# An encoder trunk on one core: transposes of the normed X moved into the memory slab ahead of them, two head transposes moved later, a convolution subtraction moved behind four copies

**Profile.** The page is one execution under the profiler, slowest core; times in us unless marked ns, Lnnn a source line. Parts: engine busy times, 40 slices in busy tenths (PEclk is TensorE's granted clock), DMA queues, the critical chain, the costliest instruction groups (busy, mean ns, idle before and its releaser), DMA issues.

```text
span 1630.6 us, 22692 instructions
## 1 busy us (share of the span) xinstructions
PE 1614.5 (99%) x8505; PEld 1378.7 (85%) x8505; DVE 1264.6 (78%) x1068; ACT 1035.8 (64%) x908; POOL 61.1 (4%) x58
## 2 busy tenths in 40 slices
PE   9999999999999999999999999999999999999997
PEld 7998989998887798888888888888888888888886
DVE  7876655554567764799888888888888888888897
ACT  6443444544356544677777777777777777777775
POOL 1000000000000101100000000000000000000100
PEclk9999999999999999999999999999999999999999
DMA  9644535555554354799999999999979999999993
GB/s 360 211 149 155 173 112 181 181 184 200 160 189 146 130 214 167 286 391 378 380 394 369 378 401 368 371 387 368 382 293 359 389 371 363 398 379 379 389 412 151
DMA packets 226635, 474.72 MB, mean 291 GB/s; under 512 B 8040, under 2 KB 53312, under 8 KB 226576
## 3 DMA queue, kind: packets, MB, share of 16 engines
q1 hardware_dynamic: 222016, 459.05, 77.1%
q0 software_dynamic: 3104, 10.66, 1.8%
q10 hardware_dynamic: 1456, 4.20, 0.6%
HBM read 466.01 MB, written 7.87 MB: 291 GB/s over the span
## 4 chain that ended last, share of the span: by engine, by line
PE 92%; DVE 4%; ACT 1%; issue 1%; DMA 1%; SPq 1%; POOL 0%; POOLq 0%; ACTq 0%; DVEq 0%
PE ps L2452 37%; PE ps L2475 18%; PE ps L1943 15%; PE ps L1909 9%; PE ps L2226 4%; PE ps L1929 3%; DVE w_lo L402 2%; PE ps L2460 1%; PE ps L2119 1%; PE ps L2139 1%; ACT w_hi L398 1%; DMA raw<-in_ev_w_in 1%; PE ps L2252 0%; PE ps L2073 0%; PE ps L2440 0%
## 5 line engine op out<-in xcount | busy, mean ns | idle before, releaser
L402 DVE TENSOR_TENSOR w_lo<-raw,w_hi 128x2048 fp32r<-128x2048 f32 x429 | 977.0, 2290 | 219.3 <-ACT w_hi L398 218.0
L398 ACT ACTIVATE w_hi<-raw 128x2048 fp32r<-128x2048 f32 x429 | 822.0, 1918 | 288.8 <-PE ps L2452 107.4
L2452 PE MATMUL ps<-w_hi,e_hi 128*128 128x512 f32 x896 | 355.2, 396 | 0.9 <-DVE w_lo L402 0.8
L2452 PE MATMUL ps<-w_hi,e_lo 128*128 128x512 f32 x896 | 349.6, 390 | 0.0
L2452 PE MATMUL ps<-w_lo,e_hi 128*128 128x512 f32 x896 | 349.0, 390 | 0.0
L2452 PEld LDWEIGHTS ps<-w_hi,e_hi 128*128 128x128 f32 x896 | 168.4, 188 | 38.2 <-DVE w_lo L402 3.1
L2452 PEld LDWEIGHTS ps<-w_hi,e_lo 128*128 128x128 f32 x896 | 168.2, 188 | 36.0
L2452 PEld LDWEIGHTS ps<-w_lo,e_hi 128*128 128x128 f32 x896 | 168.4, 188 | 33.2
L2475 PE MATMUL ps<-w_hi,at_hi 128*128 128x512 f32 x448 | 175.9, 393 | 0.3 <-DVE w_lo L402 0.3
L2475 PE MATMUL ps<-w_hi,at_lo 128*128 128x512 f32 x448 | 174.5, 389 | 0.0
L2475 PE MATMUL ps<-w_lo,at_hi 128*128 128x512 f32 x448 | 174.5, 389 | 0.0
(11 more groups left out here) (372 smaller groups left out, 1724.7 us busy)
## 6 DMA issues: line engine op xcount, KB each, us to landing
raw<-in_moe_w_up SPq DMA_DIRECT2D x112, 1024.0 KB, 7.4
raw<-in_moe_w_gate SPq DMA_DIRECT2D x110, 1024.0 KB, 7.1
raw<-in_moe_w_down SPq DMA_DIRECT2D x110, 1024.0 KB, 6.9
raw<-in_xa_wkv SPq DMA_DIRECT2D x16, 1024.0 KB, 5.1
raw<-in_ev_w_in SPq DMA_DIRECT2D x12, 1024.0 KB, 11.9
raw<-in_od_w_in SPq DMA_DIRECT2D x12, 1024.0 KB, 5.0
raw<-in_ffd_w_gate SPq DMA_DIRECT2D x11, 1024.0 KB, 5.1
raw<-in_ffd_w_up SPq DMA_DIRECT2D x11, 1024.0 KB, 5.1
```

What stands on the lines that cost most here:

```text
L398: nc.scalar.activation(w_hi[:, n % CUT, :], at_, ACT.Copy).then_inc(hi_cut, 1)
L402: nc.vector.tensor_tensor(w_lo[:, n % CUT, :], place(n, r, behind)[0], w_hi[:, n % CUT, :].bitcast(F32), ALU.subtract).then_inc(lo_cut, 1)
L2452: mm = T.matmul(ps[:, bank, :], s, m, start=(h == 0 and k == 0 and j == 0), stop=(h == 1 and k == 3 and j == 2))
```

**Old kernel.**

| | before |
|---|---|
| median of 3 runs | 1632.79 us (1632.74 to 1633.04) |
| the profiled execution | 1632.57 us, span 1630.6 us |
| TensorE matmul busy | 1614.5 us (99%) |
| VectorE busy | 1264.6 us (78%) |
| ScalarE busy | 1035.8 us (64%) |
| chain that ended last | TensorE 92%, VectorE 4%, ScalarE 1%, issue 1%, DMA 1% |
| granted TensorE clock, mean | 0.997 |

**Reference program.**

```python
def reference(x, mem, ...):
    mem_n = rms_norm(mem, mem_norm_g)
    for i in range(DEPTH):                       # DEPTH = 2
        h = rms_norm(x, mix_norm_g[i])
        if i % 2 == 0:
            x = x + even_token_mixer(h, ...)     # convolution groups and 8 retention heads
        else:
            x = x + diff_attention_mixer(h, ...) # 8 heads, each normed by itself, then @ w_out
        x = x + memory_cross_attention(rms_norm(x, xa_norm_g[i]), mem_n, xa_wq[i], xa_wkv[i], xa_wo[i])
        h = rms_norm(x, ffn_norm_g[i])
        if i % 2 == 0:
            x = x + swiglu(h, ...)               # 1024 -> 2816 -> 1024
        else:
            x = x + moe_swiglu(h, ...)           # top 2 of 8 experts, 1024 -> 3584 -> 1024
    return rms_norm(x, final_norm_g)

def memory_cross_attention(h, mem_n, wq, wkv, wo):
    q = (h @ wq).reshape(B, L, XA_HEADS, XA_HD)
    k, v = split_cols(mem_n @ wkv, (D, D))       # k and v come from the memory alone
    ...
```

**Modification.** Five places are touched. In the two cross-attentions (`xa0`, `xa1`) the 16 transposes move from behind the second memory slab into it, ahead of its third quarter, and VectorE makes `a_lo` before it copies the memory values out of the banks. At `ffn` and `x1` they move to the middle of the second memory slab, and VectorE makes five of the eight `a_lo` tiles before the copy of that slab and three after it. VectorE's subtraction for the convolution moves behind the four copies of the turned queries and keys. Head 4's transpose moves from inside the first output slab to behind it. The last two output slabs are interleaved by quarters, with head 6's transpose one quarter and head 7's three quarters into them (before: one and two).

```diff
--- before.py
+++ after.py
@@ -1248,12 +1248,12 @@
                 return f
 
             stage("evc", 6, {i: conv_event(i) for i in range(6)})
-            dve.wait_ge(conv_hi, 1)
-            V.tensor_tensor(a_lo[:, 0:4, :], ev_u, a_hi[:, 0:4, :].bitcast(F32), ALU.subtract).then_inc(conv_lo, 1)
             for b in range(4):
                 dve.wait_ge(qk_ps, b + 1)
                 dst = (ev_qt if b < 2 else ev_kt)[:, 2 * (b % 2):2 * (b % 2) + 2, :]
                 V.tensor_copy(dst, pair(4 + b)).then_inc(qk_t, 1)
+            dve.wait_ge(conv_hi, 1)
+            V.tensor_tensor(a_lo[:, 0:4, :], ev_u, a_hi[:, 0:4, :].bitcast(F32), ALU.subtract).then_inc(conv_lo, 1)
             def decayed(heads):
                 for h in heads:
                     dve.wait_ge(rs_ps, h + 1)
@@ -1302,8 +1302,10 @@
             def cross(i, xq, xv):
                 name = f"xa{i}"
                 norm(name, X, tat)
-                stage(f"v{i}b", 2, {1: v_event(0, f"v{i}b", xv, 1)})
+                stage(f"v{i}b", 2)
                 turn_lo(name, a_hi, a_lo)
+                dve.wait_ge(slab_used, FIRST[f"v{i}b"] + 2)
+                v_event(0, f"v{i}b", xv, 1)()
 
                 def q_got(k):
                     dve.wait_ge(slab_used, FIRST[f"q{i}"] + k + 1)
@@ -1366,8 +1368,11 @@
 
             cross(0, xa_q0, xa_v0)
             norm("ffn", X, tat)
-            stage("k1a", 2, {i: k_event("k1a", i, xa_k1, 2 * i) for i in range(2)})
-            turn_lo("ffn", a_hi, a_lo)
+            stage("k1a", 2, {0: k_event("k1a", 0, xa_k1, 0)})
+            turn_lo("ffn", a_hi, a_lo, tiles=range(5))
+            dve.wait_ge(slab_used, FIRST["k1a"] + 2)
+            k_event("k1a", 1, xa_k1, 2)()
+            turn_lo("ffn", a_hi, a_lo, tiles=range(5, 8))
             g = FIRST["fgu"]
 
             def ff_pair(j, r, f):
@@ -1396,8 +1401,11 @@
 
 
             norm("x1", X, tat)
-            stage("k1b", 2, {i: k_event("k1b", i, xa_k1, 4 + 2 * i) for i in range(2)})
-            turn_lo("x1", a_hi, a_lo)
+            stage("k1b", 2, {0: k_event("k1b", 0, xa_k1, 4 + 0)})
+            turn_lo("x1", a_hi, a_lo, tiles=range(5))
+            dve.wait_ge(slab_used, FIRST["k1b"] + 2)
+            k_event("k1b", 1, xa_k1, 4 + 2)()
+            turn_lo("x1", a_hi, a_lo, tiles=range(5, 8))
 
             def od_cut(i):
                 cut_lo(dve, FIRST["oq0"] + i + AHEAD)
@@ -1930,11 +1938,13 @@
                                                   stop=(h == 1 and k == 3 and j == 2))
                         mm.then_inc(slab_used, 1)
 
-            def fm_slab(n, r, bank, hi, lo, base=None):
+            def fm_slab(n, r, bank, hi, lo, base=None, halfway=None):
 
                 slab_ready(n, r)
                 wh, wl = (shaped(w[:, n % CUT, :], KT) for w in (w_hi, w_lo))
                 for o in range(2):
+                    if o == 1 and halfway is not None:
+                        halfway()
                     for k in range(KT):
                         if base is not None and o == 0:
                             pe.wait_ge(t_lo, base + k + 1)
@@ -1944,11 +1954,12 @@
                                           stop=(k == KT - 1 and j == 2))
                 mm.then_inc(slab_used, 1)
 
-            def gemm_f(name, count, hi, lo, base=None):
+            def gemm_f(name, count, hi, lo, base=None, halfway=None):
                 for i in range(count):
                     c = BANKS[name] + i
                     room(name, c + 1)
-                    fm_slab(FIRST[name] + i, 0, c % 4, hi, lo, base if i == 0 else None)
+                    fm_slab(FIRST[name] + i, 0, c % 4, hi, lo, base if i == 0 else None,
+                            halfway if i == count - 1 else None)
 
             def turn(name, src, after):
 
@@ -2102,8 +2113,14 @@
 
             def cross(i, xq, xk, xv, xa_pt):
                 name = f"xa{i}"
-                gemm_t(f"v{i}b", 1, m_hi, m_lo)
-                turn(name, tat, NORMS[name] + 1)
+                room(f"v{i}b", BANKS[f"v{i}b"] + 2)
+
+                def turn_within(k):
+                    if k == 2:
+                        turn(name, tat, NORMS[name] + 1)
+
+                slab_t(FIRST[f"v{i}b"], BANKS[f"v{i}b"], 0, m_hi, m_lo)
+                slab_t(FIRST[f"v{i}b"] + 1, BANKS[f"v{i}b"], 1, m_hi, m_lo, turn_within)
 
                 def q_slab(k):
                     c = BANKS[f"q{i}"] + k
@@ -2193,15 +2210,16 @@
             cross(0, xa_q0, xa_k0, xa_v0, xa_pt0)
 
 
-            gemm_f("k1a", 2, m_hi, m_lo)
-            turn("ffn", tat, NORMS["ffn"] + 1)
-            pe.wait_ge(acc_free, BANKS["k1b"])
+            gemm_f("k1a", 2, m_hi, m_lo, halfway=lambda: turn("ffn", tat, NORMS["ffn"] + 1))
+            pe.wait_ge(acc_free, BANKS["k1a"] + 1)
             g = FIRST["fgu"]
 
             def ff_pair(j, r, f, first=False):
                 if not first:
                     pe.wait_ge(f_low, f - 2)
                 base = TURNS["ffn"][0] if first and j == 0 else None
+                if first and j == 1:
+                    pe.wait_ge(acc_free, BANKS["k1b"])
                 fm_slab(g + 2 * j, r, 2 * (j % 3), a_hi, a_lo, base)
                 fm_slab(g + 2 * j + 1, r, 2 * (j % 3) + 1, a_hi, a_lo)
 
@@ -2229,8 +2247,7 @@
 
 
             pe.wait_ge(f_mul, 11)
-            gemm_f("k1b", 2, m_hi, m_lo)
-            turn("x1", tat, NORMS["x1"] + 1)
+            gemm_f("k1b", 2, m_hi, m_lo, halfway=lambda: turn("x1", tat, NORMS["x1"] + 1))
             def od_turn(j, src, bank):
 
                 if j % 2 == 0:
@@ -2370,11 +2387,8 @@
             d_values(4)
             d_turn(7, 4)
 
-            def in_14(k):
-                if k == 3:
-                    z_turn(4, 8)
-
-            out_slab(0, 0, in_14)
+            out_slab(0, 0, lambda k: None)
+            z_turn(4, 8)
             d_values(5)
 
             def in_15(k):
@@ -2386,12 +2400,28 @@
             out_slab(1, 0, in_15)
             d_values(7)
 
-            def in_16(k):
-                if k in (1, 2):
-                    z_turn(5 + k, 8)
-
-            out_slab(0, 1, in_16)
-            out_slab(1, 1, lambda k: None)
+            def out_k(b, k):
+
+                n, bank = FIRST["odo"] + 2 + b, BANKS["odo"] + 2 * b
+                slab_ready(n)
+                pe.wait_ge(hz_lo, 4 + k + 1)
+                wh, wl = (shaped(w[:, n % CUT, :], 4) for w in (w_hi, w_lo))
+                for t in range(2):
+                    ah, al = (a[:, 4 + k, t * P:(t + 1) * P] for a in (od_hi, od_lo))
+                    for j, (s, m) in enumerate(cuts(ah, al, wh[:, k, :], wl[:, k, :])):
+                        mm = T.matmul(ps[:, (bank + t) % 4, :], s, m, start=False, stop=(k == 3 and j == 2))
+                return mm
+
+            out_k(0, 0)
+            z_turn(6, 8)
+            out_k(0, 1)
+            out_k(0, 2)
+            z_turn(7, 8)
+            out_k(1, 0)
+            out_k(0, 3).then_inc(slab_used, 1)
+            out_k(1, 1)
+            out_k(1, 2)
+            out_k(1, 3).then_inc(slab_used, 1)
             cross(1, xa_q1, xa_k1, xa_v1, xa_pt1)
```

**Estimate beforehand.** TensorE was taken to bound the kernel, so only its small stops could go: 3.4 us at the transposes, 1.3 at the heads and 0.5 at the scores, 5.2 less 0.7 leaves 4.5, giving 1628.3 us (range 1626.5 to 1630.7).

**Effect.** About level: a run takes 0.27% less time than it did.

The changed kernel takes 1627.71 us (median of 8 runs, 1627.48 to 1629.12) beside 1632.76 us for the kernel before (median of 8): 5.05 us less, a ratio of 0.9973 (95% interval 0.9965 to 0.9982). The profiled execution took 1627.48 us, its span 1625.5 us instead of 1630.6 us. 1628.3 us was forecast.

The account below looks back on a forecast made before the run.

Parts of the forecast that it names:

- TensorE sets the pace, so a stop that goes away comes off the end: Whole kernel: TensorE is busy nearly throughout with unchanged work; the expert stage should start and end earlier by the same amount.
- Each of the four moves saves 0.85 us: Transposes at four places, half a slab earlier: the split runs under the memory slab, saving about 0.85 us each, 3.4 us.
- idle weight loads: After the sixteen transposes: weight loads idle 0.44 us until ScalarE and VectorE split the first turned tile; this should go.
- first slabs starved by the split: First two slabs after the transposes: 11.92 us instead of 11.51 us, as VectorE hands over tiles slowly; 0.41 us should go.
- The norms are ready in time: Ahead of the second layer, the tightest place: norm ends at 444.8 us, middle of the memory slab is near 445.7 us.
- The scores' wait of 0.5 us for the copies goes: Queries' scores: their 0.5 us wait for copies standing behind the convolution's subtraction should go.
- Head 4's wait of 0.7 us goes: Head 4's transpose: its 0.7 us wait for its normed output should go, given about a quarter slab or more.
- The later heads' wait of 0.6 us goes: A later head's transpose: its 0.6 us wait for the split before it should go, given about a quarter slab or more.
- 0.7 us off for new small stops: Deduction of 0.7 us because transposes break into running slabs and interleaved output slabs free their buffers later.
- The strongest way to the other side: Earlier transposes and splits delay roundings; TensorE stops about 2 us in each of four places, about 1638 us; slower: 0.04.
- 4.5 us in all: Total forecast gain: the sum of 5.2 us less 0.7 us for new small stops.

**Why the prediction's total came out close, though two of its terms were too large and the last microsecond was the clock's.**

The measured 5.05 us have two causes. The moves are worth 3.5 us, nearly all of it stops of TensorE that went away: 2.4 us at the four groups of transposes of the normed X, 0.5 us at the scores behind the query copies, 0.6 us at the heads. Another 1.3 us are TensorE's clock in the router stage, which the change does not touch: in the profiled executions it fell from 2.4 to 1.2 GHz in the kernel before and not in the changed one, and the stage took 7.24 and 5.95 us. The last 0.2 us lie ahead of every edit in the two traces and belong to neither.

That the clock is no part of the change was seen by running both kernels again. The unedited changed kernel was then profiled with the clock fallen, at 1629.12 us. The times of each kernel lie in two groups about 1.3 us apart, and every profiled execution with a fallen clock lies in the upper one. In the first comparison six of eight times of the kernel before and one of eight of the changed one lie in the upper group; in the repetition it was eight of fifteen and seven of eleven, and the difference of the medians was 3.1 us. Within a group, by the medians of all runs of both kernels, the change was worth 3.5 us both times (1631.29 against 1627.82 us, and 1632.67 against 1629.12 us).

- *TensorE sets the pace, so a stop that goes away comes off the end.* Right. From the gather of the experts' rows to the end the two traces take 968.4 and 968.3 us, and the gain ahead of it arrives whole.
- *Each of the four moves saves 0.85 us, 3.4 us in all: 0.44 us of idle weight loads and 0.41 us of first slabs starved by the split.* Right in mechanism, too large in one of the two parts. With these moves alone TensorE reached the router 2.49 us earlier, 0.62 us a move. The starved slabs gave back what was forecast: at the first cross-attention 11.92 us became 11.51 us for the same 96 matmuls. The idle weight loads did not: there the stretch with the memory slabs, the transposes and the stop took 29.20 us (146.72 to 175.92) before and 29.02 us (146.06 to 175.08) after, so 0.18 us. Weight loads run ahead of the matmuls that use them (the first one of these slabs begins 0.22 us ahead of its matmul in the changed kernel, at 174.69 and 174.91 us, and 0.03 us in the kernel before, where it had to wait), so a gap in their row is no measure of a gap in the matmuls. The matmul row of the kernel before showed about half of it at this very place:

```profile
175.92 0.36 PE L1943 MATMUL ps<-a_hi,w_hi 128*128 128x256 f32 x1 [0.23 <-DVE a_lo L1092]
```

- *The norms are ready in time for transposes half a slab earlier.* Right: the first transpose follows the memory products without a stop in all four places (at the tightest, ahead of the second layer, at 444.03 us), and the two slabs after it run at full pace.
- *The scores' wait of 0.5 us for the copies goes.* Right: the scores began 0.50 us earlier against the work ahead of them.
- *Head 4's wait of 0.7 us goes.* It did, with 0.92 us to the next slab. By the starts of rows the stop was 0.84 us and not the 0.68 us in its brackets: the transpose began 1.07 us after the matmul before it (554.09 and 555.16 us), where these matmuls follow each other in 0.23 us. Of the gain, 0.29 us was given back in the next slab, where the values of head 6 now start only once VectorE has copied head 5's.
- *The later heads' wait of 0.6 us goes.* This step failed: it was moved, not removed. Without the interleaving the changed kernel reached the router 0.06 us earlier than with it (593.81 against 593.87 us), and took 1628.07 us, or 1627.94 against 1627.82 us within the lower group. The stop is 0.57 us in the kernel before and 0.53 us in the changed one, timeline of before first:

```profile
568.96 0.41 PE L2290 MATMUL ps<-const,u 128*128 128x128 f32 x2 [0.57 <-DVE od_lo L1459]
```

```profile
565.78 0.47 PE L2412 MATMUL ps<-w_hi,od_hi 128*128 128x512 f32 x1 [0.53 <-DVE od_lo L1467]
```

 What it waits for is head 6's split, and VectorE makes that in its own order, behind the whole norm of head 7 (its timeline in the changed kernel):

```profile
562.22 0.48 DVE L1467 SCALAR_TENSOR_TENSOR od_lo<-ps,cols,od_hi 128x256 fp32r<-128x256 f32 x1
562.62 0.41 DVE L1449 COPY u<-ps 128x256 f32<-128x256 f32 x1
563.79 0.16 DVE L1455 SCALAR_TENSOR_TENSOR var<-sums,var 128x2 f32<-128x2 f32 x1 [0.76 <-ACT u L843]
564.76 0.48 DVE L1461 TENSOR_SCALAR u<-u,rstd 128x128 f32<-128x128 f32 x2 [0.81 <-POOL rstd L613]
565.16 0.48 DVE L1467 SCALAR_TENSOR_TENSOR od_lo<-ps,cols,od_hi 128x256 fp32r<-128x256 f32 x1
```

 The interleaving put head 7's transpose a quarter later, but the third quarter of the slab, ahead of it, needs the same split. A later place for the transpose could not help while a product that waits for the same result stands before it, and VectorE's order was left as it was. Whether another order there would remove the stop was not run.
- *0.7 us off for new small stops.* Of such stops the traces show the 0.3 us behind head 4.
- *The strongest way to the other side: late roundings stop TensorE for about 2 us in each of four places, 1638 us.* It did not come: TensorE waits for a rounded slab 0.2 and 0.3 us, once each, ahead of the experts, in both kernels. Its sum was off as well: 8 us of stops and no gains on 1632.8 us make about 1641 us.
- *4.5 us in all.* The moves gave 3.5 us: 1.0 us less at the transposes and 0.6 us less at the last heads, partly made up by head 4, which gave 0.2 us more, and by the 0.7 us taken off for stops of which 0.3 us came. That the time of 1627.71 us still lies close to the forecast 1628.3 us is owed to the clock, which the prediction did not have: it is luck.

What makes the clock fall in one execution and not in the next was not settled, nor why it fell so unevenly in the first comparison. Delaying the changed kernel by 3.7 us, so that it reached the router stage when the kernel before does, did not bring the fall in the profiled execution (1631.82 us in the median; clock at 1.00), and the kernel before has executions in both groups, so the moment in the kernel does not decide alone. Neither does the order of work, since the unedited changed kernel was profiled both with the fall and without it (1629.12 and 1627.48 us).

**What to carry to other kernels.**

Take a stop's size from the starts of the same work on either side of it: the idle time of the weight-load row, which runs ahead, was too large here (0.44 us for a gain of 0.18 us), and that of the matmul row off by less, either way (0.23 us for the same gain, 0.68 us for a stop of 0.84 us). Before moving an instruction away from a wait, look for whatever else needs the awaited result ahead of its new place, and for the order of the engine that makes it. Where a gain of a few microseconds is larger than its terms, look at the granted clock of every stretch, the untouched ones too, and repeat the comparison before the whole of it is put down to the change.

**What the runs showed of the hardware.**

One and the same program has executions in which TensorE's granted clock falls to 1.2 GHz for most of 4 us, and others without. It happened at the end of the router's logits, where TensorE had done 16 products of 8 columns 0.11 to 0.12 us apart. It cost 1.3 us each time (7.24 to 7.26 us from the last logits to the gather in four traces, 5.94 to 5.95 us in the three where the clock stayed up), because the 22 idle transposes of 128 columns at this place, 2.60 us at full clock in the changed kernel and 4.00 us in the kernel before, then end later than the work of VectorE beside them. The Trainium skill (TensorE: Matmul & The Clock Gate, What's actually happening) says that "the default state is throttled, and activity releases the throttle"; the trace agrees so far as the clock was back at 1.00 while TensorE still ran transposes and counts behind the logits (660 to 662 us in the kernel before). That it may or may not fall in the same program was not expected, nor that it splits the times of all these kernels into two groups.
